# One decoder step with a scan and eight experts: part of the output projection issued inside the scan, the experts' transposes in other PSUM banks, and later waits for scatters

**Profiler page.** One profiled execution on the slowest core, in us unless ns is written; L12 is line 12 of the kernel. 1 busy time (PEld: TensorE's weight loads), 2 busy tenths in 40 slices (PEclk: granted clock), 3 DMA queues, 4 the chain that ended last, 5 costly groups with the idle time before them and its releaser, 6 DMA issues.

```text
span 1678.6 us, 23931 instructions
## 1 busy us (share of the span) xinstructions
PE 1562.1 (93%) x9089; PEld 1316.3 (78%) x9089; DVE 1345.1 (80%) x1728; ACT 1109.7 (66%) x1189; POOL 183.6 (11%) x139
## 2 busy tenths in 40 slices
PE   6999979999998999789999998999999999998996
PEld 5888869999997989667777776777777777776884
DVE  5798985767667665588888897988999898997997
ACT  5554544566664544378777787778888787786775
POOL 1011100112110000011111121101311021101000
PEclk9999989999999999899999999999999999998998
DMA  5576757599994454389999999999999999999995
GB/s 169 165 176 158 188 145 204 131 291 276 259 327 160 151 151 127 106 321 400 377 375 359 399 409 370 357 381 393 409 410 400 380 409 362 398 409 352 373 356 213
DMA packets 264247, 495.05 MB, mean 295 GB/s; under 512 B 11351, under 2 KB 168279, under 8 KB 263826
## 3 DMA queue, kind: packets, MB, share of 16 engines
q1 hardware_dynamic: 249936, 456.91, 75.5%
q0 software_dynamic: 8544, 30.03, 7.7%
q10 hardware_dynamic: 5652, 6.59, 1.2%
HBM read 476.38 MB, written 17.31 MB: 294 GB/s over the span
## 4 chain that ended last, share of the span: by engine, by line
PE 60%; DVE 18%; DMA 11%; ACT 6%; issue 4%; POOL 0%; DVEq 0%; ACTq 0%; SPq 0%; POOLq 0%
PE bank L1764 7%; PE bank L1765 7%; PE bank L1766 7%; DVE raw_r L2569 6%; PE bank L1316 6%; PE bank L1317 6%; PE bank L1318 6%; PE bank L1771 4%; PE bank L1772 4%; DMA raw_w<-in_moe_w_down_dram 3%; DMA raw_w<-in_moe_w_gu_dram 3%; DMA sum_d<-moe,sidx 2%; ACT part L433 2%; DVE part L440 2%; DVE raw_r L440 2%
## 5 line engine op out<-in xcount | busy, mean ns | idle before, releaser
L2569 DVE TENSOR_TENSOR raw_r<-raw_w,part 128x2048 fp32r<-128x2048 f32 x294 | 671.7, 2313 | 89.5 <-ACT part L1162 86.1
L1162 ACT ACTIVATE part<-raw_w 128x2048 fp32r<-128x2048 f32 x294 | 559.4, 1917 | 117.1 <-DMA raw_w<-in_moe_w_gu_dram 57.8
L1316 PE MATMUL bank<-ah,part 128*128 128x264 f32 x928 | 274.6, 296 | 9.7 <-DVE xT L2183 4.9
L1318 PE MATMUL bank<-al,part 128*128 128x264 f32 x928 | 266.1, 287 | 0.0
L1316 PEld LDWEIGHTS bank<-ah,part 128*128 128x128 f32 x928 | 178.5, 192 | 15.3 <-issue 7.5
L1764 PE MATMUL bank<-part,xh 128*128 128x512 f32 x448 | 183.3, 409 | 6.8 <-DVE raw_r L2569 3.8
L440 DVE TENSOR_TENSOR raw_r<-raw_w,part 128x2048 fp32r<-128x2048 f32 (+1 forms) x65 | 137.2, 2125 | 62.0 <-ACT part L433 61.6
L1765 PE MATMUL bank<-raw_r,xh 128*128 128x512 f32 x448 | 178.3, 398 | 0.0
L1766 PE MATMUL bank<-part,xl 128*128 128x512 f32 x448 | 178.0, 397 | 0.0
L1318 PEld LDWEIGHTS bank<-al,part 128*128 128x128 f32 x928 | 177.6, 191 | 0.0
L1317 PE MATMUL bank<-ah,raw_r 128*128 128x264 f32 x608 | 174.6, 287 | 0.0
(11 more groups left out here) (494 smaller groups left out, 3128.8 us busy)
## 6 DMA issues: line engine op xcount, KB each, us to landing
raw_w<-in_moe_w_gu_dram SPq DMA_DIRECT2D x227, 1024.0 KB, 8.6
raw_w<-in_moe_w_down_dram SPq DMA_DIRECT2D x112, 1024.0 KB, 8.2
raw_w<-in_ffn_w_gu_dram SPq DMA_DIRECT2D x44, 512.0 KB, 7.4
raw_w<-in_ssd_w_in_dram SPq DMA_DIRECT2D x20, 1024.0 KB, 5.4
raw_w<-in_sgu_w_in_dram SPq DMA_DIRECT2D x16, 1024.0 KB, 6.3
raw_w<-in_ffn_w_down_dram SPq DMA_DIRECT2D x16, 704.0 KB, 7.9
raw_w<-in_state_ssm_dram SPq DMA_DIRECT2D x16, 512.0 KB, 6.8
raw_w<-in_ssd_w_out_dram SPq DMA_DIRECT2D x8, 1024.0 KB, 5.5
```

What stands on the lines that cost most here:

```text
L1162: act.activation(first_half(ND + n, 0, SLOT), raw_w[:, q, :], ACT.Copy).then_inc(S("part1"), 1)
L1316: mm(out, w[0], x[0], start=start, stop=False)
L1318: return mm(out, w[0], x[1], start=False, stop=stop)
L2569: tt(second_half(ND + n, 0, SLOT), raw_w[:, q, :], first_half(ND + n, 0, SLOT).bitcast(F32), ALU.subtract).then_inc(S("part2"), 1)
```

**Starting point.**

- time, median of 3: 1685.79 us (1680.36 to 1688.19)
- profiled execution: 1681.52 us, span 1678.6 us
- mean granted TensorE clock: 0.974
- busy: TensorE / its weight loads: 1562.1 us (93%) / 1316.3 us (78%)
- busy: VectorE / ScalarE / GpSimd: 1345.1 us (80%) / 1109.7 us (66%) / 183.6 us (11%)
- DMA: 495.05 MB, 295 GB/s over the span

**Task.**

```python
# layer 0, Mamba-2 mixer (D_INNER 2048, 32 heads, chunks of 128)
y = (y_diag + y_off).reshape(b, l, H, P) + d_skip[:, None] * xs
yg = y.reshape(b, L, D_INNER) * silu(z)
yg = yg.reshape(b, L, SSD_GROUPS, D_INNER // SSD_GROUPS)          # 4 groups
yg = yg * rsqrt(mean(yg * yg, axis=-1, keepdims=True) + EPS)
yg = yg.reshape(b, L, D_INNER) * gnorm_w
out = yg @ w_out                                                   # (2048, 1024)
...
# layer 1, mixture of experts: top 2 of 8, d_ff 3584
for e in range(8):
    gu = h @ w_gu[e]                                               # (1024, 7168)
    out = out + combine[..., e:e+1] * ((silu(gu[..., :3584]) * gu[..., 3584:]) @ w_down[e])
```

**Modification.** In the scan, the products of the output projection with inner blocks 0 to 7 leave `out_first` and are issued in the last two turns: those of output block 0 with inner blocks 0 to 5 at turn 15, those with 6 and 7 and all eight of output block 1 at turn 16, ahead of the last `group_square`. In the experts' sequence, the transposes T of blocks 0 to 4 of each large item leave the list `TURNS` and go to banks 4 and 5, with waits of their own (`turn_early`). GpSimd no longer waits for a scatter right after issuing it: the second scatter of a small item follows three tiles later, `sum_ok` three tiles (large) or six tiles (small) after the first. The down tiles of the third small item come in four groups (4, 4, 3, 3) instead of five (3, 3, 3, 3, 2), so that its last tile stands before the last nine tiles of the sequence instead of the last four.

```diff
--- before.py
+++ after.py
@@ -456,7 +456,7 @@
         LARGE = [[(True, l, k) for k in g] for l in range(MANY)
                  for g in [range(4 * j, 4 * j + 4) for j in range(7)] + [range(28, 33), range(33, 38), range(38, 42)]]
         SMALL = []
-        for k_, sizes in enumerate(((3, 3, 2, 2, 2, 2), (3, 3, 2, 2, 2, 2), (3, 3, 3, 3, 2))):
+        for k_, sizes in enumerate(((3, 3, 2, 2, 2, 2), (3, 3, 2, 2, 2, 2), (4, 4, 3, 3))):
             a_ = 0
             for size in (4,) * 7 + sizes:
                 SMALL.append([(False, k_, k) for k in range(a_, a_ + size)])
@@ -488,6 +488,8 @@
                 for c, later in uses:
                     TURNS.append((AT[False, k_, 4 * j + 3] + later, "U", k_, c))
         TURNS.sort(key=lambda use: use[0])
+        EARLY = [(use[0], use[2], use[3]) for use in TURNS if use[1] == "T" and use[3] < 5]
+        TURNS = [use for use in TURNS if use[1] != "T" or use[3] >= 5]
         USE = {use[1:]: u for u, use in enumerate(TURNS)}
         PU = len(TURNS)
 
@@ -549,7 +551,7 @@
         AGAIN = {"last_of": ("ssx_clear", 1), "last_1": ("xtr", IT), "last_2": ("x_tr", DT), "last_mm": ("la", IT),
                  "total": ("th_ready", IT),
                  "free6": ("yg_ready", IT), "free7": ("y_done", IT), "s_raw": ("ce_ready", IT), "s_first": ("m_ready", IT),
-                 "s_half": ("el_ready", IT), "e_few": ("z_ready", IT), "few_ok": ("gated", IT), "few_cur": ("yg1", IT),
+                 "s_half": ("el_ready", IT), "t_free": ("z_ready", IT), "t_turned": ("gated", IT), "few_cur": ("yg1", IT),
                  "few_idx": ("y_mm", IT), "few_x1": ("dt_abs", 1)}
 
         def again(name, n):
@@ -789,20 +791,27 @@
                         gather_few()
                 if s_ in ends:
                     many, x = ends[s_]
-                    nth = NTH[many, x]
-                    scatters = nth + sum(1 for y in ENDS[:nth] if not y[0])
-                    pool.wait_ge(S("e_y"), 2 * nth + 4)
+                    pool.wait_ge(S("e_y"), 2 * NTH[many, x] + 4)
                     if many:
                         pool.wait_ge(S("cur_ready"), x + 1)
                         add(yt, sidx[:, 0:1])
                     else:
                         pool.wait_ge(*again("few_cur", x + 1))
                         add(yt[0:FEW, :], sidx2[0:FEW, 0:1])
-                        scatters += 1
-                        pool.wait_ge(S("summed"), 16 * scatters)
-                        add(yt[FEW:CAP, :], sidx2[0:FEW, 0:1])
-                    pool.wait_ge(S("summed"), 16 * scatters + 16)
-                    pool.nop().then_inc(S("sum_ok"), 1)
+                for late, first in ((3, True), (6, False)):
+                    if s_ - late in ends:
+                        many, x = ends[s_ - late]
+                        nth = NTH[many, x]
+                        scatters = nth + sum(1 for y in ENDS[:nth] if not y[0])
+                        if many and first:
+                            pool.wait_ge(S("summed"), 16 * scatters + 16)
+                            pool.nop().then_inc(S("sum_ok"), 1)
+                        elif not many and first:
+                            pool.wait_ge(S("summed"), 16 * scatters + 16)
+                            add(yt[FEW:CAP, :], sidx2[0:FEW, 0:1])
+                        elif not many:
+                            pool.wait_ge(S("summed"), 16 * scatters + 32)
+                            pool.nop().then_inc(S("sum_ok"), 1)
                 many, x, k = TILES[s_ - 1] if s_ else (False, 0, 0)
                 if many and k in (7, 11, 15, 19, 23):
                     j, gated, up, silu = {7: (0, 0, uc, 4), 11: (1, 1, uc, 5), 15: (2, 0, uc2, 7), 19: (3, 1, uc, 9), 23: (4, 0, uc2, 11)}[k]
@@ -1160,6 +1169,11 @@
                 act.wait_ge(S(f"w{q}"), landed_)
                 act.wait_ge(S("w_used"), s_ + AHEAD + 1)
                 act.activation(first_half(ND + n, 0, SLOT), raw_w[:, q, :], ACT.Copy).then_inc(S("part1"), 1)
+                for at_, x, k in EARLY:
+                    if at_ + 1 == s_:
+                        act.wait_ge(*again("t_turned", 5 * x + k + 1))
+                        act.activation(hEh[:, 4 * k:4 * k + 4, :].rearrange("p m c -> p (m c)"), psum[4 + k % 2][:, :],
+                                       ACT.Copy).then_inc(S("m1"), 1)
                 for u, (at_, what, x, k) in enumerate(TURNS):
                     if at_ + 1 == s_:
                         if what == "GS":
@@ -1494,18 +1508,18 @@
                         ins.then_inc(S("misc"), 1)
                 if t >= 2:
                     group_square(t - 2)
+                if t >= IT - 1:
+                    pe.wait_ge(S("z_ready"), t)
+                for m, a, b in ((), ((0, 0, 6),), ((0, 6, 8), (1, 0, 8)))[max(t - IT + 2, 0)]:
+                    both = weight(20 + m)
+                    for k in range(a, b):
+                        pe.wait_ge(S("yg2"), k + 1)
+                        product(psum[m][:, 0:T], [u[:, k, :] for u in both], (zh[:, k, :], zl[:, k, :]), k == 0, False)
 
             def out_first():
 
-                pe.wait_ge(S("z_ready"), IT)
-                both = [None, None]
-                for m in range(2):
-                    both[m] = weight(20 + m)
-                    for k in range(8):
-                        pe.wait_ge(S("yg2"), k + 1)
-                        product(psum[m][:, 0:T], [u[:, k, :] for u in both[m]], (zh[:, k, :], zl[:, k, :]), k == 0, False)
-                    if m == 0:
-                        group_square(IT - 1)
+                both = [weight(20), weight(21)]
+                group_square(IT - 1)
                 for k in range(8, IT):
                     pe.wait_ge(S("yg2"), k + 1)
                     for m in range(2):
@@ -1686,6 +1700,20 @@
                     ins = tr(psum[bank][:, CAP * k:CAP * k + CAP], xg2[:, P * m:P * m + P], ident[:, :])
                 ins.then_inc(S("m_mm"), 1)
 
+            def turn_early(at_):
+
+                for after, x, k in EARLY:
+                    if after != at_:
+                        continue
+                    pe.wait_ge(S("e_h"), 7 * x + k + 1)
+                    if k >= 2:
+                        pe.wait_ge(*again("t_free", 5 * x + k - 1))
+                    elif x:
+                        pe.wait_ge(S("e_y"), 2 * NTH[True, x - 1] + 4)
+                    for b in range(4):
+                        ins = tr(psum[4 + k % 2][:, P * b:P * b + P], hx[:, k % 2, P * b:P * b + P], ident[:, :])
+                    ins.then_inc(signal("t_turned"), 1)
+
             def turn_of(at_):
 
                 for u, (after, what, x, k) in enumerate(TURNS):
@@ -1732,6 +1760,7 @@
                 if many and t == 0 and 1 <= j <= 6:
                     pe.wait_ge(S("e_silu"), 12 * x + 2 * j)
                 if many and e_t == 28:
+                    pe.wait_ge(*again("t_free", 5 * x + 5))
                     pe.wait_ge(S("e_y"), 2 * NTH[True, x - 1] + 4 if x else 2)
                 if not many and e_t == 0:
                     for half in range(2):
@@ -1745,7 +1774,9 @@
                     k = 2 * t + kk
                     kf = 2 * (e_t - 28) + kk
                     if e_t >= 28 and kf % 4 == 0:
-                        if many:
+                        if many and kf < 20:
+                            pe.wait_ge(*again("t_free", 5 * x + kf // 4 + 1))
+                        elif many:
                             pe.wait_ge(*freed_by(USE["T", x, kf // 4]))
                         else:
                             pe.wait_ge(*again("s_half", 7 * x + kf // 4 + 1))
@@ -1771,6 +1802,7 @@
                             mm(out[:, :], x1, w[0][:, kk, c], start=first, stop=False)
                             ins = mm(out[0:FEW, :], x2, w[1][:, kk, c], start=False, stop=False)
                 ins.then_inc(S("w_used"), 1)
+                turn_early(s_)
                 turn_of(s_)
 
             free = {6: again("free6", FIRST6 + -(-PU // 2) - MANY * USES // 2), 7: again("free7", FIRST7 + PU // 2 - MANY * USES // 2)}
@@ -2604,6 +2636,12 @@
                         dve.wait_ge(S("e_h"), 7 * x + 5)
                         product(5, es[:, 1, :], psum[0][:, :], 12)
                         product(6, es[:, 2, :], psum[1][:, :], 12)
+                for at_, x, k in EARLY:
+                    if at_ + 1 == s_:
+                        dve.wait_ge(S("m1"), 9 * x + 2 + k + 1)
+                        tt(hEl[:, 4 * k:4 * k + 4, :].rearrange("p m c -> p (m c)"), psum[4 + k % 2][:, :],
+                           hEh[:, 4 * k:4 * k + 4, :].rearrange("p m c -> p (m c)").bitcast(F32),
+                           ALU.subtract).then_inc(signal("t_free"), 1)
                 for at_, what, x, k in TURNS:
                     u = USE[what, x, k]
                     if what == "IDXL" and at_ + 2 == s_:
```

**Forecast.** It took TensorE and the weight stream to be both nearly full in the experts' sequence. Removed stalls of about 13 us, less some 2 us for the stream, scan 0, gave 1685.8 - 11 = 1675 us, range 1667 to 1684.

**Effect.** Run time went down by 1.3%.

| | before | after |
|---|---|---|
| time, median of 3 | 1685.79 us (1680.36 to 1688.19) | 1663.80 us (1662.37 to 1667.05) |
| profiled execution, span | 1681.52 us, 1678.6 us | 1663.80 us, 1662.0 us |
| busy TensorE / VectorE / ScalarE | 1562.1 / 1345.1 / 1109.7 us | 1557.9 / 1348.8 / 1109.5 us |
| DMA | 495.05 MB, 295 GB/s | 495.05 MB, 298 GB/s |

The ratio is 0.9867 with an interval of 0.9831 to 0.9903. The same kernel, measured again beside the kernel before in the last experiment, gave 0.9904 (0.9872 to 0.9935). Work and bytes are the same; what went is idle time.

A forecast was written before the change was run, and what follows sets the result against it.

The forecast's parts named there:

- The end of the sequence: End of the experts' sequence: ScalarE's 9.8 us wait for `sum_ok`, idling TensorE 7.2 us, goes whole: about 7 us.
- GpSimd's product: Middle of the experts' sequence: GpSimd's wait for two scatters delays a product of hidden units; TensorE's 3.1 us should go.
- The transposes: Experts' sequence: small items' transposes wait three times, 7.9 us, for a T's subtraction; perhaps half, 3 to 4 us, goes.
- The weight stream: Experts' sequence: the weight stream, close to its limit, takes back some 2 us of the gain.
- The scan: Last turns of the scan: the last sum of squares comes 1 to 2 us later or earlier, by clock; put at 0.

The follow-up runs named there:

- the last experiment: The whole change, unchanged, run again beside the kernel before on the same chip as groups and banks together: 1666.21 us, ratio 0.9904.

**Why the prediction was too small.**

The prediction said 1675 us, 11 us faster, in a range of 1667 to 1684; measured were 1663.8 us, and 1666.2 us when the kernel was run again. The direction and the two mechanisms that carry the gain were right. What failed is the sum. It priced the stalls by idle time alone, although slow products follow some of them; it took only half of the waits of the transposes; it counted 3.1 us for GpSimd's product, of which nothing was seen in a time; and it took off 2 us for the weight stream, which nothing bears out.

**What caused the gain.** The new groups of the third small item and the new banks for the transposes gave 17.5 us when they were put in together without the rest (13.5 to 21.4); the whole change, on the same chip, gave 16.1 us (10.9 to 21.5). The groups alone gave 7.2 us (3.4 to 11.1) and the banks alone 5.9 us (3.2 to 8.8). Both remove stalls of TensorE, which is busy 83 of 84 us in a good stretch of this stage, so that little of its idle time is made up elsewhere.

**The end of the sequence, predicted as 7 us.** The reason was right: ScalarE waited 9.8 us for the signal of the third small item's scatters ahead of the last eviction, the next split stood behind that, and TensorE idled 7.2 us. With the new groups alone, GpSimd's waits untouched, the stall was gone. The price was mis-sized because it counted only the idle time. Behind the stall TensorE's products came 0.43 us apart for 5.2 us, at a granted clock of 0.50, and then 0.23 us apart, which costs 2.4 us more. The stall cost 9.6 us in all, and this is shown twice: by its rows, and by the loop in which it lies, whose products take 90.0 to 90.6 us from first to last in the three kernels with the old groups and 80.3 to 80.4 us in the five with the new. That the time of the groups alone, 7.2 us, is so near the predicted 7 is in part luck: in that kernel's trace 2.7 us of the 9.6 were lost again in other stretches, where two executions of one and the same code differ by up to 4 us.

**GpSimd's product, predicted as 3.1 us.** This step is not borne out. With the later waits added to the new groups the time did not change measurably, and added (with the scan) to groups and banks neither, though the intervals would hide 3 us. By the traces the sequence took 811.9 us without and 811.6 us with them, and 800.5 us without and 801.3 and 801.5 us with them where the banks are new. The wait of 3.1 us did go, but others came up within a few tiles: of 2.0 us for a T's subtraction without the banks, of 2.5 to 2.7 us for a split of VectorE with them. The later waits were not tried without the new groups, since the signal after the last small item would then come behind the end of the sequence.

**The transposes, predicted as 3 to 4 us.** The mechanism was right: transposes of small items shared banks 6 and 7 with five transposes T that now use banks 4 and 5. The term was too small. Of the three waits of 7.9 us not half but two, 5.3 us, went, and the second of them (2.44 us) was also followed by slow products, 0.43 us apart for 3 us. In the traces the stretches around the two are shorter by 3.1 and by some 4.3 us in the kernels with the new banks, 7 us and more; with the banks alone the time fell by 5.9 us.

**The weight stream, predicted to take 2 us back.** No trace shows this. In the good stretch TensorE was busy 83 of 84 us before and after, with 409 and 407 GB/s arriving, and where the stall went the rate rose from 374 to 392 GB/s without a new wait of TensorE there. A loss of 2 us is too small for the times to rule out.

**The scan, predicted as 0.** It held: alone it gave a ratio of 1.0000, with 3.5 us either way. VectorE's wait for the last sum of squares fell from 3.26 to 1.38 us, so locally 1.9 us came free, while the granted clock of 228 to 243 us rose from 0.54 to 0.89. In the trace of the scan alone the experts' sequence does not begin earlier for it (718.4 us, before 718.3). Where the 1.9 us are lost was not looked for.

**The range.** It was drawn about single terms, and left out that the time of the kernel before itself varies: 35 executions lay between 1676 and 1694 us. The first measured difference of 22 us has an interval of 16 to 28 us; the second, 16 us, one of 11 to 21. What the two parts gave alone adds up to 13 us, and some 14 us with the prices read from the traces. The rest up to 16 or 22 us has no cause of its own that a run shows, and is no more than what the intervals leave open.

**What to carry to other kernels.**

When TensorE is nearly full, price a stall by its idle time and by the products that run slowly behind it; the distance between starts of products shows where that ends. The stall of 7 us had such a stretch in all three kernels that have it, but of the waits of 2.4 to 3.1 us some had one and some not, the same wait even: the 3.1 us behind GpSimd had it in the kernel before and not with the new groups alone. So look for the stretch in the trace, and do not add it by rule. Before counting a removed wait, look for the next wait close behind it on the same engine. And where work in a fixed sequence ends with a slow chain of transfers, moving its last tile a few tiles forward can do alone what a rewrite of the waits was meant to do.

**What was not expected of the hardware.**

In the profile of after one split by VectorE took twice its time. Most of the 294 take 2.29 us; this one ran while GpSimd issued its second scatter and computed its product, which the later waits had moved there. VectorE's timeline:

```profile
1009.08 2.29 DVE L2601 TENSOR_TENSOR raw_r<-raw_w,part 128x2048 fp32r<-128x2048 f32 x1 [0.83 <-ACT part L1171]
1011.57 4.56 DVE L2601 TENSOR_TENSOR raw_r<-raw_w,part 128x2048 fp32r<-128x2048 f32 x1 [0.20 <-ACT part L1171]
```

GpSimd's timeline:

```profile
1009.50 3.15 POOL L766 DMA_INDIRECT sum_d<-moe,sidx  x1 [8.15 <-DMA sum_d<-moe,sidx]
1012.21 1.77 POOL L819 TENSOR_TENSOR scratch<-raw_w 128x512 f32<-128x512 f32 x1
```

It is the split for which TensorE waited 2.7 us:

```profile
1016.28 0.47 PE L1795 MATMUL bank<-part,xh 128*128 128x512 f32 x1 [2.72 <-DVE raw_r L2601]
```

The collision itself is common and follows one pattern in the traces. Where a `tensor_tensor` of GpSimd starts first and ends more than 0.2 us behind the split's start, the split is longer and ends 2.15 us behind GpSimd's end. Where the split starts first, it takes 2.27 to 2.33 us (2.45 to 2.50 us once in four of the eight traces). In after one operation of GpSimd meets a split of each kind; VectorE, and then GpSimd:

```profile
1366.60 2.29 DVE L2601 TENSOR_TENSOR raw_r<-raw_w,part 128x2048 fp32r<-128x2048 f32 x1 [1.06 <-ACT part L1171]
1368.81 2.83 DVE L2601 TENSOR_TENSOR raw_r<-raw_w,part 128x2048 fp32r<-128x2048 f32 x1
...
1366.65 2.84 POOL L824 TENSOR_TENSOR hE<-scratch,hE 128x256 fp32r<-128x256 f32 x1
```

The Trainium skill, page "SBUF — State Buffer", section "SBUF: two separate sides", says that a VectorE operation with two SBUF inputs and a GpSimd operation that reads SBUF hold a shared pair of ports exclusively, the one that starts first for its whole instruction. The trace agrees in these cases. The long split is the one that does not fit by its start, which lies 0.64 us before that of GpSimd's product; its end fits, 2.15 us behind the product's. When the same kernel was run again, GpSimd's product started 0.35 us before the split there, and the split took 3.57 us. GpSimd's spans are rough in the profile, so the order may not be what it seems, and no experiment took the collision alone.
